# A hybrid encoder on one Trainium2 core: the program order of the RWKV pair stage is rearranged

**Profiler page.** How to read it: one execution, slowest core, us unless ns; L and a number is a source line. 1 busy time by engine, 2 the same in 40 slices (tenths; PEclk the granted TensorE clock), 3 DMA queues, 4 the chain that set the end, 5 groups by cost and what they waited for, 6 DMA issues and landing times.

```text
span 1989.7 us, 45604 instructions
## 1 busy us (share of the span) xinstructions
PE 1711.0 (86%) x20212; PEld 1347.5 (68%) x20212; DVE 892.4 (45%) x1135; ACT 716.4 (36%) x1096; POOL 609.7 (31%) x314
## 2 busy tenths in 40 slices
PE   4999668888888888778999999968787699999995
PEld 2777257777777777555777888846565478888884
DVE  3755654465455444444333441045764454444103
ACT  3332233333333332235343332224443354444221
POOL 0432232222232120142333344433111334444443
PEclk8999889999999999889999999989898899999998
DMA  7231000111110100234654233201011123323321
GB/s 298 86 124 32 27 7 8 45 30 30 46 51 9 46 26 5 76 138 190 242 224 177 85 111 102 84 31 59 26 49 37 63 64 95 95 84 109 101 86 42
DMA packets 43883, 161.12 MB, mean 81 GB/s; under 512 B 3664, under 2 KB 18256, under 8 KB 40912
## 3 DMA queue, kind: packets, MB, share of 16 engines
q1 hardware_dynamic: 43728, 158.75, 23.2%
HBM read 156.64 MB, written 2.10 MB: 80 GB/s over the span
## 4 chain that ended last, share of the span: by engine, by line
PE 76%; DVE 13%; ACT 4%; POOL 3%; issue 2%; DMA 1%; ACTq 0%; DVEq 0%; SPq 0%; POOLq 0%
PE ps L531 14%; PE ps L532 14%; PE ps L533 14%; PE ps L794 3%; PE ps L632 2%; PE ps L633 2%; PE ps L634 2%; PE ps L558 2%; PE ps L830 2%; DVE x_res L1551 2%; DVE area L1800 1%; DVE area L1895 1%; PE ps L786 1%; PE ps L812 1%; DVE area L1481 1%
## 5 line engine op out<-in xcount | busy, mean ns | idle before, releaser
L1973 POOL TENSOR_TENSOR split_w<-raw_w,split_w 128x1024 fp32r<-128x1024 f32 (+1 forms) x148 | 380.8, 2573 | 739.2 <-ACT split_w L1135 739.2
L532 PE MATMUL ps<-h_lo_pad,split_w 128*128 128x512 f32 x800 | 320.8, 401 | 0.0
L531 PE MATMUL ps<-h_hi,split_w 128*128 128x512 f32 x704 | 283.0, 402 | 18.4 <-DVE h_lo_pad L1490 18.4
L1135 ACT ACTIVATE split_w<-raw_w 128x1024 fp32r<-128x1024 f32 (+1 forms) x148 | 167.2, 1130 | 354.1 <-PE ps L533 353.9
L533 PE MATMUL ps<-h_hi,split_w 128*128 128x512 f32 x704 | 279.5, 397 | 0.0
L531 PE MATMUL ps<-ff_hi,split_w 128*128 128x512 f32 x448 | 178.7, 399 | 9.0 <-DVE h_lo_pad L1490 9.0
L531 PEld LDWEIGHTS ps<-h_hi,split_w 128*128 128x128 f32 x704 | 133.7, 190 | 69.6 <-issue 29.5
L533 PE MATMUL ps<-ff_hi,split_w 128*128 128x512 f32 x448 | 175.6, 392 | 0.0
L532 PEld LDWEIGHTS ps<-h_lo_pad,split_w 128*128 128x128 f32 x800 | 151.8, 190 | 33.7 <-issue 0.5
L1565 DVE SCALAR_TENSOR_TENSOR ffs<-ffs,fcur 128x512 f32<-128x512 f32 x44 | 82.5, 1876 | 176.5 <-ACT ffs L1168 176.5
L533 PEld LDWEIGHTS ps<-h_hi,split_w 128*128 128x128 f32 x704 | 133.0, 189 | 31.8
(11 more groups left out here) (264 smaller groups left out, 3411.2 us busy)
## 6 DMA issues: line engine op xcount, KB each, us to landing
raw_w<-in_ffn_up SPq DMA_DIRECT2D x88, 512.0 KB, 3.6
raw_w<-in_ffn_down SPq DMA_DIRECT2D x32, 704.0 KB, 4.0
late_a<-in_ada_w SPq DMA_DIRECT2D x7, 2048.0 KB, 8.3
late_b<-in_ada_w SPq DMA_DIRECT2D x7, 2048.0 KB, 9.3
o_res<-in_proj_w SPq DMA_DIRECT2D x24, 512.0 KB, 3.6
area<-in_ada_w SPq DMA_DIRECT2D x12, 1024.0 KB, 6.1
area<-in_ada_w SPq DMA_DIRECT2D x4, 2048.0 KB, 21.3
x_res<-in_xT SPq DMA_DIRECT2D x2, 2048.0 KB, 11.7
```

Source lines behind the costliest of these rows:

```text
L531: mm(bank, wh[:, o:o + P], hi[:, t], start=(t == 0), stop=False)
L532: mm(bank, wh[:, o:o + P], lo[:, t], start=False, stop=False)
L1135: A(split_w[:, r % 2, 0, 0:cols], raw_w[:, r, 0:cols], ACT.Copy).then_inc(w_hi, 1)
L1973: G.tensor_tensor(split_w[:, r % 2, 1, 0:cols], raw_w[:, r, 0:cols], split_w[:, r % 2, 0, 0:cols].bitcast(F32), ALU.subtract).then_inc(w_l ...
```

**Timings so far.**

- three runs: 1995.46, 1997.2, 2003.59 us (median 1997.2)
- profiled execution: 1991.52 us, its span 1989.7 us
- TensorE: busy 1711.0 us, 86%
- VectorE, ScalarE, GpSimd: busy 892.4, 716.4, 609.7 us
- pair loop: from about 252 to 830 us; a full stage takes about 70 us
- chain of waits: TensorE 76%, VectorE 13%, ScalarE 4%, GpSimd 3%

**Reference program.**

```python
w_log = w0 + tanh(xw @ wA) @ wB
decay = exp(-exp(-softplus(-w_log) - 0.5))
a = sigmoid(a0 + (xa @ aA) @ aB)
kk = k * k_k; kk = kk / max(norm(kk), 1e-12)
kd = k * (1 + (a - 1) * k_a)
y = scan(r, decay[0], kd[0], v, -kk, kk * a[0]) + scan(r, decay[1], kd[1], v, -kk, kk * a[1], reverse=True)
yn = groupnorm(y) * lnx[0] + lnx[1]
o = (yn + sum(r * (kd[0] + kd[1]) * r_k) * v) * g
```

**Patch.** Only the order of instructions and the order of two PSUM banks change; no instruction is added or removed, and no engine takes over another's work.

- TensorE: `select_half(2b+1)` goes ahead of `solved(p, 0)`, `group_variance(b)` behind `first_factors(q)`, `lora_decays(r)` from behind the factors of level 1 into level 2 before the factors, `bonus_sum(r)` from level 3 into level 4 before the factors.
- Banks: the two directions of rates and decays go to banks 1 and 7 instead of 7 and 1, so that `solved(p, 1)` and `solved(p, 2)` wait for the first of each two sigmoids only.
- ScalarE: `modulation_columns(2b+1)` goes ahead of the square, `decays(r)` into level 2.
- VectorE: `rates(r)` goes behind the masks of level 2, `decays_back(r)` behind the masks of level 4.

```diff
--- before.py
+++ after.py
@@ -677,13 +677,13 @@
                     mm(ps[:, 7, x * 2 * P:(x + 1) * 2 * P], pair_cols[lo:hi, 2 * P:3 * P], key_inv[lo:hi, :],
                        start=True, stop=True).then_inc(key_mm, 1)
 
-            def lora_rates(r, banks=(7, 1)):
+            def lora_rates(r, banks=(1, 7)):
 
                 pe.wait_ge(keyed, r + 1)
                 for n in range(NDIR):
                     second_lora(ps[:, banks[n], :], 1, n)
 
-            def lora_decays(r, banks=(7, 1)):
+            def lora_decays(r, banks=(1, 7)):
 
                 if r:
                     pe.wait_ge(evac, 4 * r + 2)
@@ -918,40 +918,42 @@
                     from_values(p, 0)
                 if norms_:
                     group_mean(b)
+                if 0 <= b < ADA_PAIRS:
+                    select_half(2 * b + 1)
                 if scans:
                     solved(p, 0)
                 if solves:
                     first_factors(q)
+                if norms_:
+                    group_variance(b)
                 for l in range(LEVELS):
                     if solves:
                         level_system(q, l)
                     if l == 0:
                         if scans:
                             next_state(p, 0)
-                        if norms_:
-                            group_variance(b)
-                        if 0 <= b < ADA_PAIRS:
-                            select_half(2 * b + 1)
                         if prepares:
                             key_scales(r)
                     elif l == 1:
                         if scans:
                             if prepares:
-                                pe.wait_ge(evac, 4 * r + 2)
+                                pe.wait_ge(evac, 4 * r + 1)
                             solved(p, 1)
                     elif l == 2:
                         if scans:
                             from_state(p, 2)
+                        if prepares:
+                            lora_decays(r)
                     elif l == 3:
                         if scans:
                             next_state(p, 2)
                         if norms_:
                             gate(b)
-                        if prepares:
-                            bonus_sum(r)
                     else:
                         if scans:
                             solved(p, 3)
+                        if prepares:
+                            bonus_sum(r)
                     if solves:
                         level_factors(q, l)
                     if l == 0:
@@ -962,12 +964,10 @@
                     elif l == 1:
                         if scans:
                             next_state(p, 1)
-                        if prepares:
-                            lora_decays(r)
                     elif l == 2:
                         if scans:
                             if prepares:
-                                pe.wait_ge(evac, 4 * r + 4)
+                                pe.wait_ge(evac, 4 * r + 3)
                             solved(p, 2)
                     elif l == 3:
                         if scans:
@@ -1270,7 +1270,7 @@
                 act.wait_ge(projected, count)
                 A(dst, ps[:, bank, :], ACT.Sigmoid, bias=pc(col)).then_inc(evac, 1)
 
-            def rates(r, banks=(7, 1), first=0):
+            def rates(r, banks=(1, 7), first=0):
 
                 act.wait_ge(pcols, r + 1)
                 if r:
@@ -1278,7 +1278,7 @@
                 for n in range(NDIR):
                     sigmoid(4 * r + first + n + 1, t_a[n], banks[n], 2 + n)
 
-            def decays(r, banks=(7, 1), first=2):
+            def decays(r, banks=(1, 7), first=2):
 
                 act.wait_ge(pcols, r + 1)
                 for n in range(NDIR):
@@ -1319,6 +1319,8 @@
                     modulation_row(2 * b + 1)
                 if scans:
                     right_sides(p, 0)
+                if 0 <= b < ADA_PAIRS:
+                    modulation_columns(2 * b + 1)
                 if norms_:
                     act.wait_ge(centred, b + 1)
                     A(c_sq, o_res[:, b, :], ACT.Square).then_inc(dev_sq, 1)
@@ -1327,13 +1329,13 @@
                         act.wait_ge(mmm[n], LEVELS * q + 1)
                         A(mc[:, n, :, :], chunks(ps[:, 2 + n, :]), ACT.Copy).then_inc(mev[n], 1)
                 for l in range(LEVELS):
-                    if l == 0 and 0 <= b < ADA_PAIRS:
-                        modulation_columns(2 * b + 1)
                     if l == 0 and norms_:
                         act.wait_ge(var_mm, b + 1)
                         A(c_b, ps[:, 6, :], ACT.Sqrt, bias=ct[:, K_EPS + 1:K_EPS + 2]).then_inc(var_root, 1)
                     if l == 2 and scans:
                         right_sides(p, 2)
+                    if l == 2 and prepares:
+                        decays(r)
                     if solves:
                         for n in range(NDIR):
                             if l < LEVELS - 1:
@@ -1350,9 +1352,6 @@
                             right_sides(p, 1)
                         if prepares:
                             rates(r)
-                    elif l == 1:
-                        if prepares:
-                            decays(r)
                     elif l == 3:
                         if scans:
                             right_sides(p, 3)
@@ -1811,6 +1810,8 @@
                     elif l == 2:
                         if norms_:
                             finish(b, 2)
+                        if prepares:
+                            rates(r)
                     elif l == 3:
                         if scans:
                             state(p, 2)
@@ -1822,6 +1823,7 @@
                         if scans:
                             solution(p, 3)
                         if prepares:
+                            decays_back(r)
                             bonus(r, 1)
                     if solves and l < LEVELS - 1:
                         dve.wait_ge(tmm[1], (LEVELS - 1) * q + l + 1)
@@ -1829,16 +1831,11 @@
                     if l == 1:
                         if scans:
                             state(p, 1)
-                        if prepares:
-                            rates(r)
                     elif l == 2:
                         if scans:
                             solution(p, 2)
                         if prepares:
                             decays(r)
-                    elif l == 3:
-                        if prepares:
-                            decays_back(r)
                 if prepares:
                     products(r, 0)
                     products(r, 1)
```

**Predicted.** TensorE's instruction list was taken as the bound, with about ten idle microseconds a stage; 8.0 - 0.5 + 3.5 + 9.0 + 21.2 + 6.0 + 7.0 = 54 us off 1991.5, plus a 5.7 median offset, gave 1943, range 1932 to 1963.

**Effect.** Run time went down by 2.6%.

The changed kernel takes 1948.57 us (median of four runs, 1946.16 to 1949.95) against 1999.61 for the kernel before in runs beside it: a ratio of 0.9744, interval 0.9719 to 0.9769, some 51 us less. The forecast was 1943. The profiled execution took 1948.47 us.

A forecast was written before the change was run, and what follows sets the result against it.

The forecast's parts named there:

- A: Level 0, stages 1 to 5: moved products fill TensorE's waits, 8.0 us gained; last line, stages 6 and 7: -0.5 us.
- B: Bank order: solved(p, 1) waits for one sigmoid instead of two, 0.6 us less in six stages, 3.5 us gained.
- C: Level 2: masks start ahead of VectorE's rates while TensorE does other products; 1.5 us in six stages, 9.0 us gained.
- D: Levels 3 and 4: the bonus_sum wait and the mask waits behind VectorE's backward scan go, 21.2 us gained.
- G: Clock in stages 0 to 5: six of eight falls to half clock go, 7 us gained, bounds 0 and 9.
- E: Stage -1: waits for masks and bonus_sum shrink from 12.0 to 6.0 us, 6.0 us gained, bounds 3 and 9.
- rival 3: Levels 2 to 4: fillers do not hide, gaps reappear one place on; without those 30 us, 1973 us; chance 0.07.
- Rival 1: The clock does not come back; falls move to the remaining waits for identities and table load; 1950 us, chance 0.15.
- The tail of VectorE: After level 4's masks: two subtractions meet GpSimd's products, tail 2.0 us later, inside 2.3 of slack, no stall.
- rival 2: VectorE's tail is late: four GpSimd meetings stall TensorE 2.8 us at the grams in six stages; 1960 us, chance 0.12.
- Rival 4: Gram masks of stages -1 to 5: tail 11.4 us late, stalls outweigh the gain, slower than before, 2007 us; chance 0.02.

The follow-up runs named there:

- small_mod: The changed kernel with only an eighth of each modulation half loaded (later modulations come out wrong): 1950.65 us, ratio 0.9765 to the kernel before.
- preload: The changed kernel with a one-column sigmoid on ScalarE at level 0, so its table loads before the rates need it: 1951.25 us, ratio 0.9776 to the kernel before.

**Why the prediction was right, point by point.**

The time and the direction came out; 48.7 us were forecast for stages 0 to 5 (A without its last line 8.0, B 3.5, C 9.0, D 21.2, G 7.0) and 43.3 were measured. For the rest of the sum see E.

**A, B, C and D, the waits.** Forecast 41.7 us, gone 41.3. The signs named beforehand are there: no row for L677 and L697, `solved(p, 1)` at 1.0 instead of 1.6, the identities at 0.9 a stage (5.4 in six) where 0.8 was named, masks waited for once, 1.0 us in stage 0 where 0.4 was expected. The five full stages take 60.95 to 63.82 us, 62.5 in the mean. Neither `group_variance` nor the moved rates made anything late: no L772 behind the first level and no L1830 of level 2 is waited for. That excludes rival 3.

**The missing step.** The sum took every microsecond of wait as a microsecond of time. 8.4 of them came back as gaps in which TensorE waits for no other engine. Two of them, in stages 1 and 2 on TensorE, the second in the middle of a group of 64 products of the same kind:

```profile
418.67 0.27 PE L888 MATMUL ps<-area,sx 64*64 64x64 f32 x2 [1.58 <-issue]
...
475.54 1.38 PE L794 MATMUL ps<-area 64*64 64x64 f32 x40 [1.43 <-issue]
```

and the instruction queue, first in stages 0 to 5 (packets, MB, share of 16 DMA engines), then from 416.0 to 417.4 us, the time just ahead of the first gap's end:

```profile
q8 instruction: 88, 1.44, 1.5%
...
q8 instruction: 1, 0.02, 5.7%
```

These 88 packets of 16 KB go with the 22588 matmuls and weight loads of these stages, one packet for some 256 instructions. The one packet in the second row begins at 416.04 us and takes 1.28 us (5.7% of 16 times 1.4 us); the first gap ends 1.35 us after it. The trace's records of packets and instructions say the same of every such gap: all 22 end 1.2 to 1.6 us after the end of a packet of this queue, where of the 16 waits with a named releaser one does. And counted along TensorE's whole list (matmuls, weight loads, and the register and semaphore instructions between them), the 22 instructions that end these gaps stand a multiple of 256 apart, to within one; the named waits stand anywhere. With the early table load this holds for all 31 gaps, in the kernel before for all five. So these gaps are waits for the next block of 256 instructions. This fits that they grow as the other waits go (2.2, 10.6, 16.1 us in before, after and the early table load), that smaller modulation transfers don't change them, and what fewer instructions did. What sets the pace of the blocks no run here shows. The sign was there before: the stages from 6 on already had 4.8 us of such gaps.

**G, the clock.** Six of eight falls were expected to go, worth 7 us; all eight went, and busy time is 10.4 us less, just beyond the upper bound of 9. Rival 1 (the clock doesn't come back) is excluded, though the identities still hold TensorE for 0.9 us a stage. That the busy time goes with the falls shows in the other profiles of the same matmuls: 347.1 to 350.4 us with no fall, 352.2 with three, 352.6 with five, 354.6 with six, 356.7 with seven, 358.0 and 360.0 with eight and nine.

**The tail of VectorE.** Two operations were to be hit, 2.0 us, inside 2.3 of slack. In stage 3 two were, but not these two; in the other stages a third place came to it. VectorE in stage 3:

```profile
541.92 1.29 DVE L1799 TENSOR_TENSOR area<-ps,ct 128x512 f32<-128x512 f32 x2 [0.73 <-PE ps L772]
...
543.45 2.28 DVE L1703 TENSOR_TENSOR_SCAN area<-ct,area 128x512 f32<-128x512 f32 x1
545.77 1.58 DVE L1706 TENSOR_TENSOR area<-area 128x512 f32<-128x512 f32 x1
547.38 0.69 DVE L1708 TENSOR_TENSOR area<-area 128x512 f32<-128x512 f32 x1
...
553.51 2.47 DVE L1849 TENSOR_TENSOR area<-ps,ct 128x512 f32<-128x512 f32 x4
```

GpSimd over the same time:

```profile
543.37 1.28 POOL L2038 TENSOR_TENSOR area<-h_pad 128x512 f32<-128x512 f32 x1 [6.95 <-ACT h_pad L1292]
544.60 2.19 POOL L2039 TENSOR_TENSOR area<-h_pad 128x512 f32<-128x512 f32 x1
```

The scan takes 2.28 instead of 1.21 us, the first subtraction 1.58 instead of 0.69, the second nothing more: 1.07 + 0.89 = 1.96 us. The two engines take turns: the scan ends 1.08 us after L2038, L2039 1.06 after the scan, L1706 0.56 after L2039. Then GpSimd has nothing left to do until L1708 has released the next exponentials, which ends this round at two meetings. The round after it, with GpSimd's products of direction 1, was there before too. But in five of the six stages it now reaches one thing more, the copies of L1731 (L1732 before); stage 3, the one that was read, had that already. In stage 2, before and after:

```profile
505.87 0.36 DVE L1732 COPY pend<-area 128x2 f32<-128x2 f32 x4
...
487.41 1.45 DVE L1731 COPY pend<-area 128x2 f32<-128x2 f32 x4
```

From the scan to the last product VectorE's work is longer by 2.0 us in stages 3 and 5 and by 2.2 to 2.8 in the other four. So the tail is up to 0.8 us longer than the 2.0 counted, and rival 2 stayed away by what slack was left. The rule of the Trainium skill (SBUF — State Buffer, "Who interferes with whom") agrees in the rows of stage 3, each engine blocking the other in turn; what was taken wrongly was which operations would meet, and that the scan, which has two SBUF inputs as well, is one of them. The gram mask (L1849) now follows the work before it without the 1.49 us of idle of the earlier trace rows, and the slack left is some 0.4 us by the run with the longer tail, 0.3 to 1.7 us by the rows. So "no stall" was right, with little in hand. Rival 4 would have needed a tail 11.4 us later.

**E, stage -1: this step failed.** 6.0 us were forecast, bounds 3 and 9; measured -0.7. Its waits, 250 to 313 us (they answer to the earlier trace rows):

```profile
PE ps L786 <- DVE area L1799: 5.4, 4, 3.1
PE ps L816 <- DVE area L1849: 4.6, 1, 4.6
```

The waits of masks and `bonus_sum` fell from 12.0 to 5.4 where 3.0 was expected; the grams wait 4.6 (0.4 before) instead of the 3 expected. Level 3 is the worst (3.1, forecast 2.2): the forward scan meets GpSimd's keys there and takes 2.09 us instead of 1.22, which the working didn't have. That leaves 2.4 us of gain, against 6. The rest is the clock, of which the step had nothing: from 262.9 us on it stands at 0.51, the 1.2 GHz level, where the same stretch of before had 1.00:

```profile
262.90:269.80 6.90, 6.75 (x224) 5.08 (x227) 2.73 (x4) 1.78 (x4) 0.00 (x0) 1.00 0.02 5
```

By the mean clock of the stage (0.86 after, 0.90 before) that is some 17 us at half clock instead of 12. Between VectorE's copies L1792 and L1830 of level 0 (L1793 and L1828 before) pass 271.20 - 261.83 = 9.37 us instead of 6.53. The profiles of `small_mod` and `preload`, where the first fall comes near 284, give 58.33 and 58.63 us for this stage, a gain of 1.3 to 1.6. How much the falls alone move this stage shows in the run with the banks alone, whose edit has no wait to shorten there: it took 66.34 us, with five stretches at half clock. Fillers of other pairs are few here, so the moves leave idle time where they fill the other stages.

**Profile and median.** The 5.7 us between the profiled execution of before and its median were carried over as an offset. The changed kernel has none (1948.47 and 1948.57). So the sum was 11 us too good on the profiled time (E 6.7, stages 0 to 5 5.4, the last stages 1.3, less 2.1 after the loop), and the offset hid half of that. That the forecast of 1943 came within 6 us of 1948.57 is to that extent luck.

**What to carry to other kernels.**

Products of other work put between a result and its mask do take away TensorE's waits as counted (41.3 us of 41.7), and also bring back a clock that fell behind these gaps. But once the named waits are short, waits for the next block of instructions take over a part of the gain, and in this kernel's stages fewer, wider instructions then gained where one more wait removed did not. When work is moved to the end of an engine's list, count first what else that engine's shared partner does there, and measure the slack by making the moved work longer. The stage that fills the pipeline has few fillers and should be followed on its own.

**What was not expected of the hardware.**

- The scan of VectorE is lengthened by a GpSimd operation beside it, 1.21 to 2.28 us, as a subtraction is, 0.69 to 1.58. All eight first subtractions are hit after the change (shortest, median and longest in ns):

```profile
L1706 DVE TENSOR_TENSOR area<-area x8: 1570/1578/1578, 240.1 to 668.0; 128x512 f32<-128x512 f32 x8
```

- An early load of ScalarE's table took 6.2 us of waits off TensorE's list and gave back no time: the gaps without a releaser took up 5.5 of them.
- These gaps stand only at multiples of 256 instructions along TensorE's list, and end 1.2 to 1.6 us after a 16 KB packet of the instruction queue has come: 22 gaps and 10.6 us in six stages, 31 gaps and 16.1 us with the early table load.
- Each of the eight falls of the clock began at most 0.9 us after an idle stretch of TensorE: five after 2.6 to 2.8 us in level 4, one after 1.9 us at `bonus_sum`, two at level 0 after 1.1 and 0.9 us close together. Such a gap does not always bring a fall: stage 3 has one of 2.79 us and no fall. With the gaps filled, all eight falls went, and 10.4 us of busy time with them, 1.3 a fall.
